# Token mixers: choosing the valid one of two keys before the softmax, and parting its turned probabilities with masks on GpSimd

## The chip, the cores and the metric

One core of a Trainium2 chip runs the whole program. The metric is the device time of one execution in microseconds; for the kernel before it is the median of three runs. Engines are named as in the profile: PE (TensorE matmuls), DVE (VectorE), ACT (ScalarE), POOL (GpSimd), SP (the queue that issues the DMAs).

## The reference

The program is one decoder layer on 2048 tokens: a normalization and one input projection, three token mixers side by side, their gated merge, and a routed expert network. The change lies in the first of the three mixers, attention over a sliding window of 128 places with 8 query heads, 2 key heads of 64 and a sink per head:

```
qb  = q.reshape(B, nb, 128, 2, 4, 64)        # nb = 16 blocks of 128
kb, vb = band(k), band(v)                    # each block beside the block before it: 256 keys
scores = einsum('bnqhgd,bnkhd->bnhgqk', qb, kb) * 64 ** -0.5
diff = 128 + arange(128)[:, None] - arange(256)[None, :]
mask = (diff >= 0) & (diff < 128) & not_pad
scores = where(mask, scores, -1e30)
probs = softmax(concatenate([scores, sink]))[..., :-1]
out = einsum('bnhgqk,bnkhd->bnqhgd', probs, vb)
```

With a window as long as a block, each place j of the 128 has for each query exactly one valid key of two: that of the query's own block where j <= i, that of the block before where j > i. The other two mixers are retention (a state of 4 x 128 x 256 carried from block to block, with rotary queries and keys) and attention to 256 memory tokens.

## The kernel before

`mix_tokens` runs between the input projection and the branch projections. It works on 16 tiles of 128 tokens. Its order is written out by hand for each engine: `pipelined` calls a function `step(a, f, b)` on every engine, with a the tile being prepared (norms, rotation, turned queries), f the tile whose scores are made, and b the tile whose probabilities are turned and whose outputs are made. There are 17 steps: one without b, 14 full ones in a loop, one without a, one with b alone. Engines meet by semaphores only, and each engine takes its instructions strictly in the order written.

PSUM is shared out by hand: `S_ps` (two banks) holds first the memory scores and then, twice, the window scores of four heads; `F1`, `F2` hold turned queries and keys; `O` (two banks) the retention output; `T[0]` and `T[1]` (one bank each) hold, in a fixed sequence of uses, turned probabilities, turned scales, window and memory outputs, the state's increments and the turned retention output.

For four heads at a time, `window_scores(f, u)` (PE) writes a bound of 0 or -1e30 into `S_ps` by a matmul of `keep` (L1269) and adds the scores of 2 x 128 keys (L1275). `window_tops(f, u)` (DVE) takes the maximum over the 256 keys of each head (L1143), scales it (L1146) and takes the minimum with the sinks (L1150). `weigh(f, u)` (ACT) takes the exponential of 256 columns per head with the row sums (L1008). In the next step PE turns the probabilities in sixteen transposes (L1240) in two rounds, `EARLY_PROBS` and `LATE_PROBS`, ACT copies them to `probsT` (L998), and PE multiplies them with the values of both blocks (L1355) to the window output, which DVE scales (`scale_out`, L1157).

The order of DVE in a step is: sums of squares, statistics of the retention output, `window_tops(f, 0)`, the inverse root (a shift trick and three Newton rounds of three small operations, L648 to L657), reciprocal, key and query rotation (L1068 to L1074), `window_tops(f, 1)`, window output, decayed products (L1194), state update (L1200), normalization and gate of the retention output (L1206, L1211), memory output, key rotation, gate and memory maxima. POOL widens two reciprocals (L935, L936) and, once the memory maxima are made, multiplies queries and keys with the rotary tables in four products (L921).

Of the kernel before, what the change touches and what calls it, by code (L numbers as in the profile page):

```python
# [29 lines left out]
P = 128  # L30
# [609 lines left out]
PREPARED = 8  # L640
# [65 lines left out]
def mix_tokens(nc, io, ident, eps, memory, branch):  # L706
# [15 lines left out]
    with ExitStack() as c:  # L722
        def sb(name, cols, n=1):
# [17 lines left out]
        probs, probsT = sb("probs", SWA_H * 2 * P, 2), sb("probsT", SWA_H * 2 * P)  # L741
# [6 lines left out]
        keep, turn_keep = (c.enter_context(nc.sbuf_tensor(f"x_{n}", [P, cols], F32R)) for n, cols in (  # L748
            ("keep", 4 * P), ("turn_keep", P)))
# [26 lines left out]
            (1, 1, 1, 2, 1, 1, 1), (1, 1, 1, 1, 2, 1, 1)))]  # L776
# [18 lines left out]
        widened = sig("widened", 2)  # L795
        stated, aggregated, rscaled, gated = (
# [24 lines left out]

        def window_heads(u):
            return [2 * (2 * u + j) + g for g in range(SWA_KV) for j in range(2)]

        EARLY_PROBS, LATE_PROBS, STATE, MEMORY_PROBS, NORMS = (0, 0), (1, 1), (3, 4), (4, 5), (6, 6)
        WINDOW_OUT, MEMORY_OUT = 2, 5
        WINDOW_SCALE, MEMORY_SCALE = 2, 3
# [3 lines left out]
        def _(sp):  # L831
# [36 lines left out]
            def following_window_values(b):  # L868
                T[0].wait_filled(sp, b.t, WINDOW_OUT)
                load_window_values(b.plus(1))  # L870
# [41 lines left out]
        def _(pool):  # L912
            def prepare(a):
                t, z = a.t, zt[a.i]
                pool.wait_ge(z_in[a.i].sem, z_in[a.i].after(a.r))
                if not is_tile(t, 0):

                    pool.wait_ge(rot_made.sem, rot_made.after(t - 1))
                for x0, dst, tab in ((RQ0, qc, 0), (RQ0, qs, 1), (RK0, kc, 2), (RK0, ks, 3)):
                    table = rope[a.i][:, tab * RET_H * HALF:(tab + 1) * RET_H * HALF]  # L920
                    pool.tensor_tensor(  # L921
                        dst[:].rearrange("p (h a d) -> p h a d", a=2, d=HALF),
                        z[:, x0:x0 + RQ].rearrange("p (h a d) -> p h a d", a=2, d=HALF),
                        heads(table, RET_H).unsqueeze(2).to_broadcast([P, RET_H, 2, HALF]),
                        ALU.mult).then_inc(roped.sem, 1)

            def step(a, f, b):
# [19 lines left out]
        def _(act):  # L947
# [55 lines left out]

            def weigh(f, u):
                act.wait_ge(negated.sem, negated.after(f.t, u + 1))
                for n, h in enumerate(window_heads(u)):
                    cols = slice(h * 2 * P, (h + 1) * 2 * P)
                    act.activation(probs[f.i][:, cols], S_ps[:, n * 2 * P:(n + 1) * 2 * P], ACT.Exp, bias=neg[:, h:h + 1],  # L1008
                                   scale=rstd[f.i][:, h:h + 1], accum_out=rsum[:, h:h + 1]).then_inc(exped.sem, 1)

            def step(a, f, b):
# [10 lines left out]
                if b:  # L1022
                    take_both(b, EARLY_PROBS, probsT, 0)
                if a:
                    open_gate(a)
                if b:
                    take_both(b, LATE_PROBS, probsT, 1024)
                if f:
                    weigh(f, 0)
                    take(F1, t, 2, rkT[:])  # L1030
                    take(F2, t, 1, rqT[:])
                if b:
                    take(T[1], b.t, WINDOW_SCALE, window_scale[:])
                    take(T[1], b.t, MEMORY_SCALE, memory_scale[:])
# [8 lines left out]
                if a:  # L1043
                    take_queries(a)
                    take_key(a)
# [9 lines left out]
        def _(dve):  # L1055
# [51 lines left out]
            def prepare(a):  # L1107
# [9 lines left out]
                dve.tensor_copy(keep[:], masks[:]).then_inc(prepared.sem, 1)  # L1117
                dve.tensor_copy(turn_keep[:], ident[:]).then_inc(prepared.sem, 1)
# [33 lines left out]
            def scale_out(b, n, use, scale, scale_use, at):  # L1152

                dve.wait_ge(o_out[b.i].sem, o_out[b.i].after(b.r - 1))
                T[1].wait_taken(dve, b.t, scale_use)
                T[n].wait_filled(dve, b.t, use)
                dve.tensor_tensor(oT[b.i][:, at * P:(at + 4) * P], T[n].ps[:], scale[:], ALU.mult).then_inc(T[n].taken.sem, 1)  # L1157

            def step(a, f, b):
# [26 lines left out]
                if f:  # L1186
                    window_tops(f, 1)
                    dve.wait_ge(negated.sem, negated.after(t))
                    dve.tensor_tensor(sk[:], sinks[:], neg[:], ALU.add).then_inc(sunk.sem, 1)
                if b:  # L1190
                    scale_out(b, 0, WINDOW_OUT, window_scale, WINDOW_SCALE, 0)
                if f:
                    F2.wait_filled(dve, t, 2)
                    dve.tensor_tensor(inT[:], F2.ps[:, 0:RET_H * P], decayT[:], ALU.mult).then_inc(F2.taken.sem, 1)  # L1194
                if b:
                    for h in range(RET_H):
# [5 lines left out]
                                                 op1=ALU.add).then_inc(region.taken.sem, 1)  # L1202
                    dve.wait_ge(rstd_steps.sem, rstd_steps.after(b.t + 2))
# [8 lines left out]
                    scale_out(b, 0, MEMORY_OUT, memory_scale, MEMORY_SCALE, 12)  # L1212
# [13 lines left out]
            for r in (F1, F2, O, T[0], T[1]):  # L1226
                r.taken.open(dve)
            dve.memset(state[:], 0.0).then_inc(prepared.sem, 1)
# [7 lines left out]
        def _(pe):  # L1236
# [13 lines left out]
            def memory_scores(f):  # L1250

                F1.wait_taken(pe, f.t, 0)
                for h in range(MEM_H):
                    if h % 2 == 0:
                        pe.wait_ge(exped.sem, exped.after(f.t - 1, SWA_H - 2 + h))
# [4 lines left out]
            def window_scores(f, u):  # L1260

                first = 2 * P if is_tile(f.t, 0) else 0
                bound = keep[:, first:first + 2 * P].unsqueeze(1).to_broadcast([P, 2, 2 * P])
                for g in range(SWA_KV):
                    if u == 0:
                        pe.wait_ge(mexped.sem, mexped.after(f.t, 2 * (g + 1)))
                    else:
                        pe.wait_ge(exped.sem, exped.after(f.t, 2 * (g + 1)))
                    pe.matmul(S_ps[:, g * 512:(g + 1) * 512], turn_keep[:], bound, start=True, stop=False)  # L1269
                for j in range(2):  # L1270
                    for n, keys in enumerate((kT[1 - f.i], kT[f.i])):
                        for g in range(SWA_KV):
# [3 lines left out]
                                           keys[rows, :], start=False, stop=j == 1 and n == 1)  # L1276
# [41 lines left out]
            def step(a, f, b):  # L1318
                if b:
# [12 lines left out]
                    turn_both(b, EARLY_PROBS, probs[b.i], 0)  # L1332
# [5 lines left out]
                if b:  # L1338
                    turn_both(b, LATE_PROBS, probs[b.i], 8)
# [4 lines left out]
                if b:  # L1344
                    pe.wait_ge(widened.sem, widened.after(b.t))
                    turn(T[1], b.t, WINDOW_SCALE, cuts(rnorm, 0, 4))

                    pe.wait_ge(vals_in[b.i].sem, vals_in[b.i].after(b.r))
                    T[0].wait_free(pe, b.t, WINDOW_OUT)
                    T[1].wait_taken(pe, b.t, LATE_PROBS[1])  # L1350
                    for h in range(SWA_H):
                        rows = slice((h % 2) * SWA_D, (h % 2 + 1) * SWA_D)
                        for n, v in enumerate((vals[1 - b.i], vals[b.i])):
                            at = (2 * h + n) * P
                            mm = pe.matmul(T[0].ps[rows, (h // 2) * P:(h // 2 + 1) * P], v[:, rows],  # L1355
                                           probsT[:, at:at + P], start=(n == 0), stop=(n == 1))
                    mm.then_inc(T[0].filled.sem, 1)
# [9 lines left out]
                if b:  # L1367
                    turn(T[1], b.t, MEMORY_SCALE, cuts(rnorm, 4, 4))
# [14 lines left out]
                if b:  # L1383
# [1514 lines left out]
```

## Time and profile before

| | us |
|---|---|
| median of 3 runs | 4737.01 |
| lowest, highest | 4736.28, 4743.16 |
| the profiled execution | 4734.41 |
| its span in the profile | 4732.7 |
| PE busy | 4573.0 (97%) |
| DVE busy | 2969.9 (63%) |
| ACT busy | 2178.1 (46%) |
| POOL busy | 429.2 (9%) |

Shares of busy time are means over all stages. The token mixers take the stretch from about 1250 to 1652 us of the span; in it the order of work within one step of 24 us decides, and the timelines of the engines, laid side by side, show it. Busy times of instructions overlap, since an instruction is listed until its last result; from the start of one to the start of the next is what it costs its engine.

### The profile page before, as it was taken

The page shows a single profiled execution, that of the slowest core. Times are in us where ns is not written, and L with a number is a line of the kernel's source. Part 1 is how long each engine was busy: PE and PEld are TensorE (multiplying, and loading weights), DVE is VectorE, ACT ScalarE, POOL GpSimd, SP SyncE. Part 2 cuts the span into 40 slices and gives each one's busy share as a digit, 9 for nine tenths or more (in the row PEclk, how much of TensorE's full clock was granted, in tenths as well). Part 3 has the DMA queues.
Part 4 walks back from the last instruction along what each step waited for, and adds up shares of the span by engine and source line. Part 5 has one row for each costly group of instructions (what it writes and reads, how often), then busy time and mean ns, then how long its engine had stood idle before and what let it go on. Part 6 is the DMA issues. An engine that isn't in the chain of part 4 may idle for free.

```text
span 4732.7 us, 95983 instructions
## 1 busy us (share of the span) xinstructions
PE 4573.0 (97%) x29200; PEld 4200.7 (89%) x29201; DVE 2969.9 (63%) x5648; ACT 2178.1 (46%) x4081; POOL 429.2 (9%) x432
## 2 busy tenths in 40 slices
PE   6999999999899899999699999999999999999998
PEld 5888888888577778878699999999999999999998
DVE  7555565555588744355677777777666656565564
ACT  5222222222377631122366766666555555555454
POOL 0000000000122200012210011011010101010100
PEclk7999999999899999999799999999999999999999
DMA  5332342232444443454467777677666657565664
GB/s 197 108 114 104 116 167 102 105 119 87 159 159 163 151 169 133 141 179 139 144 212 230 225 223 214 211 219 214 190 201 189 204 182 210 177 203 179 182 185 136
DMA packets 571970, 797.71 MB, mean 169 GB/s; under 512 B 51232, under 2 KB 516640, under 8 KB 564896
## 3 DMA queue, kind: packets, MB, share of 16 engines
q1 hardware_dynamic: 548176, 718.01, 45.6%
q0 software_dynamic: 23632, 77.67, 6.9%
q8 instruction: 86, 1.41, 0.1%
q14 instruction: 76, 0.62, 0.0%
HBM read 645.79 MB, written 149.75 MB: 168 GB/s over the span
## 4 chain that ended last, share of the span: by engine, by line
PE 50%; DMA 0%; DVE 0%; issue 0%; ACT 0%; POOL 0%; POOLq 0%; DVEq 0%; ACTq 0%; SPq 0%
PE e_acc L2749 11%; PE e_acc L2750 11%; PE e_acc L2751 11%; PE e_acc L2743 8%; PE e_acc L2744 4%; PE e_xT L2708 2%; PE e_yp L2717 1%; PE e_acc L2747 1%; PE e_acc L2746 1%; DMA e_xg<-h,e_rec_in 0%; DMA e_raw<-in_w_up 0%; DVE e_x_both L2605 0%; DVE e_wlo L2599 0%; ACT e_x_both L2482 0%; DVEq L2323 0%
## 5 line engine op out<-in xcount | busy, mean ns | idle before, releaser
L2599 DVE TENSOR_TENSOR e_wlo<-e_raw,e_whi 128x512 fp32r<-128x512 f32 x1552 | 1051.3, 687 | 502.3 <-ACT e_whi L2475 485.3
L2475 ACT CAST e_whi<-e_raw 128x512 fp32r<-128x512 f32 x1552 | 955.6, 647 | 176.8 <-DMA e_raw<-in_w_up 148.6
L631 PE MATMUL p_acc<-p_hi,a_hi 128*128 128x464 f32 x1792 | 670.7, 374 | 10.2 <-DVE p_lo L521 10.2
L633 PE MATMUL p_acc<-p_hi,a_lo 128*128 128x464 f32 x1792 | 669.7, 374 | 0.0
L632 PE MATMUL p_acc<-p_lo,a_hi 128*128 128x464 f32 x1792 | 667.1, 372 | 0.0
L2749 PE MATMUL e_acc<-e_x_both,e_whi 128*128 128x264 f32 (+6 forms) x2176 | 640.2, 294 | 0.0
L2751 PE MATMUL e_acc<-e_x_both,e_whi 128*128 128x264 f32 (+6 forms) x2176 | 637.4, 293 | 0.0
L2750 PE MATMUL e_acc<-e_x_both,e_wlo 128*128 128x264 f32 (+6 forms) x2176 | 637.3, 293 | 0.0
L2749 PE MATMUL e_acc<-e_ahi,e_whi 128*128 128x264 f32 (+11 forms) x2048 | 595.7, 291 | 0.3 <-DVE e_alo L2645 0.3
L2751 PE MATMUL e_acc<-e_alo,e_whi 128*128 128x264 f32 (+11 forms) x2048 | 584.8, 286 | 0.0
L2750 PE MATMUL e_acc<-e_ahi,e_wlo 128*128 128x264 f32 (+11 forms) x2048 | 584.5, 285 | 0.0
L2743 PE MATMUL e_acc<-e_x_both,e_whi 128*128 128x464 f32 (+4 forms) x1680 | 564.3, 384 | 4.1 <-DVEq L2667 2.6
L473 ACT CAST p_hi<-p_raw 128x928 fp32r<-128x928 f32 x192 | 176.7, 969 | 626.2 <-PE p_acc L633 626.2
L2744 PE MATMUL e_acc<-e_x_both,e_wlo 128*128 128x232 f32 (+4 forms) x1680 | 458.7, 273 | 0.0
L2749 PEld LDWEIGHTS e_acc<-e_x_both,e_whi 128*128 128x128 f32 x2176 | 409.6, 188 | 0.0
L2750 PEld LDWEIGHTS e_acc<-e_x_both,e_wlo 128*128 128x128 f32 x2176 | 409.6, 188 | 0.0
L2751 PEld LDWEIGHTS e_acc<-e_x_both,e_whi 128*128 128x128 f32 x2176 | 409.5, 188 | 0.0
L2749 PEld LDWEIGHTS e_acc<-e_ahi,e_whi 128*128 128x128 f32 x2048 | 388.0, 189 | 0.5 <-DVE e_wlo L2599 0.5
L2750 PEld LDWEIGHTS e_acc<-e_ahi,e_wlo 128*128 128x128 f32 x2048 | 388.1, 189 | 0.0
L2751 PEld LDWEIGHTS e_acc<-e_alo,e_whi 128*128 128x128 f32 x2048 | 387.5, 189 | 0.0
L631 PEld LDWEIGHTS p_acc<-p_hi,a_hi 128*128 128x128 f32 x1792 | 337.1, 188 | 50.0 <-issue 10.5
L633 PEld LDWEIGHTS p_acc<-p_hi,a_lo 128*128 128x128 f32 x1792 | 337.0, 188 | 42.2
(353 smaller groups left out, 7729.0 us busy)
## 6 DMA issues: line engine op xcount, KB each, us to landing
e_raw<-in_w_up SPq DMA_DIRECT2D x1040, 256.0 KB, 3.2
e_raw<-in_w_down SPq DMA_DIRECT2D x512, 256.0 KB, 4.1
p_raw<-in_w_in SPq DMA_DIRECT2D x64, 928.0 KB, 4.6
z<-p_z SPq DMA_DIRECT2D x32, 928.0 KB, 4.0
z<-p_u SPq DMA_DIRECT2D x32, 928.0 KB, 3.9
b_gates<-z SPq DMA_DIRECT2D x16, 1536.0 KB, 7.2
oT<-x_oT SPq DMA_DIRECT2D x16, 1024.0 KB, 9.7
b_raw<-oT SPq DMA_DIRECT2D x15, 1024.0 KB, 9.7
```

The costliest lines, as they stand in the source:

```text
L473: act.copy(w_hi[slot(b, j)][:, ks, :], operand[j][:, ks, :]).then_inc(hi_made.sem, 1)
L631: pe.matmul(out, a_hi[:, j, at], hi[:, k, :], start=k == 0, stop=False)
L632: pe.matmul(out, a_hi[:, j, at], lo[:, k, :], start=False, stop=False)
L633: mm = pe.matmul(out, a_lo[:, j, at], hi[:, k, :], start=False, stop=k == HALF_K - 1)
L2475: act.copy(held(w_hi, u), loaded(u)).then_inc(hi_made.sem, 1)
L2599: dve.tensor_tensor(held(w_lo, u), loaded(u), held(w_hi, u).bitcast(F32), ALU.subtract).then_inc(lo_made.sem, 1)
L2708: mm = pe.transpose(xT[:, k * P:(k + 1) * P], xg[i][:, k * P:(k + 1) * P], ident[:])
L2743: pe.matmul(wide, whi, both, start=k == 0, stop=False)
L2744: mm = pe.matmul(out, wlo, hi[:, k, 0:width], start=False, stop=False)
L2749: pe.matmul(out, whi, hi[:, k, 0:width], start=k == 0, stop=False)
L2750: pe.matmul(out, wlo, hi[:, k, 0:width], start=False, stop=False)
L2751: mm = pe.matmul(out, whi, lo[:, k, 0:width], start=False, stop=k == KD - 1)
```

## The change

The scores of the two blocks are no longer masked by a bound; for each place the valid one of the two is chosen. ACT copies the scores of the earlier block to `chosen` (in tile 0 a constant of -1e30), DVE's `copy_predicated` writes the scores of the own block over them where j <= i, and maxima and exponentials run over 128 instead of 256 columns per head. The next step turns 8 blocks of probabilities instead of 16; POOL multiplies the turned blocks with two 0/1 masks into `thenT` (the keys of the block before) and `nowT` (the own). The bound's matmuls go. The order changes with it: the window output's products move behind the turned memory queries and probabilities, both scales are turned together, the state update moves ahead of `window_tops(f, 1)`, `open_gate` on ACT moves behind the exponentials, both `scale_out` stand behind the gate, and POOL's `part(b)` stands between the query and the key products. The load of the next window values now waits for the window output at its new place.

```diff
         def _(pool):
+            def part(b):
+                for region, t, use in both(b, PROBS):
+                    cols = slice(512 * (region is T[1]), 512 * (region is T[1]) + 512)
+                    region.wait_taken(pool, t, use)
+                    for dst, mask in ((thenT, earlier_keys), (nowT, own_keys)):
+                        pool.tensor_tensor(heads(dst[:, cols], 4), heads(nowT[:, cols], 4),
+                                           mask.unsqueeze(1).to_broadcast([P, 4, P]), ALU.mult).then_inc(parted.sem, 1)
...
-                    prepare(a)
+                    rotate_queries(a)
+                if b:
+                    part(b)
+                if a:
+                    rotate_keys(a)
...
         def _(act):
+            def take_earlier(f, u):
+                out = by_key_head(chosen[u])
+                if is_tile(f.t, 0):
...
+                else:
+                    act.wait_ge(scored.sem, scored.after(f.t, u + 2))
+                    act.copy(out, scores_of(0)).then_inc(based.sem, 1)
...
                 if b:
-                    take_both(b, EARLY_PROBS, probsT, 0)
-                if a:
-                    open_gate(a)
-                if b:
-                    take_both(b, LATE_PROBS, probsT, 1024)
+                    take_both(b, PROBS, nowT, 0)
                 if f:
-                    weigh(f, 0)
+                    take_earlier(f, 0)
                     take(F1, t, 2, rkT[:])
                     take(F2, t, 1, rqT[:])
...
                 if f:
-                    weigh(f, 1)
-                    act.wait_ge(sunk.sem, sunk.after(t))
-                    act.activation(sk[:], sk[:], ACT.Exp).then_inc(sk_exped.sem, 1)
+                    take_earlier(f, 1)
+                    weigh(f, 0)
...
             def window_tops(f, u):
                 dve.wait_ge(scored.sem, scored.after(f.t, u + 2))
-                dve.tensor_reduce(of_pair(mx[:], u), S_ps[:].rearrange("p (g j k) -> p g j k", g=SWA_KV, j=2), AX,
-                                  ALU.max).then_inc(maxed.sem, 1)
+                dve.wait_ge(based.sem, based.after(f.t, u + 1))
+                stand(dve, idle)
+                dve.copy_predicated(by_key_head(chosen[u]),
+                                    in_tile.bitcast(I32).unsqueeze(1).unsqueeze(1).to_broadcast([P, SWA_KV, 2, P]),
+                                    scores_of(1)).then_inc(selected.sem, 1)
+                dve.wait_ge(selected.sem, selected.after(f.t, u + 1))
+                dve.tensor_reduce(of_pair(mx[:], u), by_key_head(chosen[u]), AX, ALU.max).then_inc(maxed.sem, 1)
...
             def window_scores(f, u):
-                first = 2 * P if is_tile(f.t, 0) else 0
-                bound = keep[:, first:first + 2 * P].unsqueeze(1).to_broadcast([P, 2, 2 * P])
-                for g in range(SWA_KV):
-                    if u == 0:
-                        pe.wait_ge(mexped.sem, mexped.after(f.t, 2 * (g + 1)))
-                    else:
-                        pe.wait_ge(exped.sem, exped.after(f.t, 2 * (g + 1)))
-                    pe.matmul(S_ps[:, g * 512:(g + 1) * 512], turn_keep[:], bound, start=True, stop=False)
+                if u == 0:
+                    pe.wait_ge(mexped.sem, mexped.after(f.t))
+                else:
+                    pe.wait_ge(selected.sem, selected.after(f.t, 1))
...
                 if a:
                     turn_queries(a)
                 if b:
+                    pe.wait_ge(vals_in[b.i].sem, vals_in[b.i].after(b.r))
+                    T[WINDOW].wait_free(pe, b.t, OUTS[WINDOW])
+                    pe.wait_ge(parted.sem, parted.after(b.t))
+                    for h in range(SWA_H):
+                        rows, cols = slice((h % 2) * SWA_D, (h % 2 + 1) * SWA_D), slice(h * P, (h + 1) * P)
+                        for n, (v, weights) in enumerate(((vals[1 - b.i], thenT), (vals[b.i], nowT))):
+                            mm = pe.matmul(T[WINDOW].ps[rows, (h // 2) * P:(h // 2 + 1) * P], v[:, rows],
+                                           weights[:, cols], start=(n == 0), stop=(n == 1))
+                    mm.then_inc(T[WINDOW].filled.sem, 1)
```

## Rows read from the trace of the kernel before

**Rows 1.** Stage windows: busy us of each engine, PEclk, DMA share, GB/s.
```profile
1420.00:1480.00 60.00, 57.17 (x476) 48.26 (x475) 47.81 (x136) 43.27 (x110) 19.41 (x16) 1.00 0.53 184
```

**Rows 2.** Timeline of PE over one step: start, us, instruction, count, idle before.
```profile
1443.21 0.59 PE L1326 MATMUL o_ps<-x_z,x_inT 128*128 128x256 f32 x2
...
1446.66 1.04 PE L1240 MATMUL t_ps<-ident,x_probs 128*128 128x128 f32 x8
1447.45 0.71 PE L1269 MATMUL scores_ps<-x_keep,x_turn_keep 128*128 128x512 f32 x2
1448.10 1.16 PE L1275 MATMUL scores_ps<-x_kT,x_qT 64*128 64x128 f32 x16
...
1451.66 2.02 PE L1355 MATMUL t_ps<-x_probsT,x_vals 128*64 128x128 f32 x32
1453.61 0.73 PE L1269 MATMUL scores_ps<-x_keep,x_turn_keep 128*128 128x512 f32 x2
...
1458.07 2.00 PE L1376 MATMUL t_ps<-x_z,x_rkn 128*128 128x256 f32 x8 [0.68 <-DVE x_oT L1157]
...
1465.57 1.89 PE L1256 MATMUL scores_ps<-mkT,x_mqT 128*128 128x256 f32 x8
1467.30 0.59 PE L1326 MATMUL o_ps<-x_z,x_inT 128*128 128x256 f32 x2
```

**Rows 3.** Timeline of DVE over the same step.
```profile
1445.51 0.68 DVE L1061 TENSOR_REDUCE x_ss<-x_sq 128x4 f32<-128x512 f32 x1
...
1449.31 1.22 DVE L1143 TENSOR_REDUCE x_mx<-scores_ps 128x4 f32<-128x1024 f32 x1 [0.48 <-PE scores_ps L1275]
...
1450.76 0.16 DVE L1150 TENSOR_TENSOR x_neg<-x_mx,x_nsinks 128x4 f32<-128x4 f32 x1
...
1451.32 0.18 DVE L652 TENSOR_TENSOR x_root<-x_rstd 128x18 f32<-128x18 f32 x1
...
1453.85 0.42 DVE L1074 TENSOR_TENSOR x_rqn<-x_qs,x_qc 128x256 f32<-128x256 f32 x1
1455.48 1.22 DVE L1143 TENSOR_REDUCE x_mx<-scores_ps 128x4 f32<-128x1024 f32 x1 [1.21 <-PE scores_ps L1275]
...
1459.24 1.61 DVE L1200 SCALAR_TENSOR_TENSOR x_state<-x_state,t_ps 128x256 f32<-128x256 f32 x4 [0.63 <-PE t_ps L1376]
...
1462.70 1.23 DVE L1211 TENSOR_TENSOR x_rnorm<-x_rnorm,x_gate 128x1024 f32<-128x1024 f32 x1
1464.33 0.69 DVE L1157 TENSOR_TENSOR x_oT<-t_ps,x_sq 128x512 f32<-128x512 f32 x1 [0.40 <-PE t_ps L1389]
```

**Rows 4.** Timeline of POOL: the first and last of four products of that step.
```profile
1445.10 1.27 POOL L921 TENSOR_TENSOR x_qc<-x_z,x_rope 128x512 f32<-128x512 f32 x1 [1.04 <-DVE x_mneg L1104]
...
1448.79 1.28 POOL L921 TENSOR_TENSOR x_ks<-x_z,x_rope 128x512 f32<-128x512 f32 x1
```

**Rows 5.** Timeline of ACT: copies of turned probabilities in that step.
```profile
1447.30 1.07 ACT L998 COPY x_probsT<-t_ps 128x512 f32<-128x512 f32 x2
```

**Rows 6.** Timelines of POOL, then of DVE, in the prologue.
```profile
1231.49 1.26 POOL L921 TENSOR_TENSOR x_kc<-x_z,x_rope 128x512 f32<-128x512 f32 x1
1232.71 1.45 POOL L921 TENSOR_TENSOR x_ks<-x_z,x_rope 128x512 f32<-128x512 f32 x1
...
1231.63 1.40 DVE L1073 TENSOR_TENSOR x_rqn<-x_qc,x_qs 128x256 f32<-128x256 f32 x1 [2.74 <-POOL x_qs L921]
1232.95 1.49 DVE L1074 TENSOR_TENSOR x_rqn<-x_qs,x_qc 128x256 f32<-128x256 f32 x1
```

**Rows 7.** Timeline of PE in the first step: two waits.
```profile
1262.11 0.50 PE L1269 MATMUL scores_ps<-x_keep,x_turn_keep 128*128 128x512 f32 x1 [1.45 <-ACT x_probs L1008]
...
1270.48 1.11 PE L1240 MATMUL f_ps<-ident,x_z 128*128 128x128 f32 x4 [2.61 <-ACT x_mqT L965]
```

**Rows 8.** Windows of 1 us in the first step: PE busy, PEclk, DMA.
```profile
1270.00:1271.00 1.00, 0.52 (x3) 0.68 0.00 0
...
1273.00:1274.00 1.00, 1.00 (x5) 0.61 0.81 122
```

More of the change, by code:

```diff
@@ L747, in mix_tokens @@
         masks = sb("masks", 4 * P)
-        keep, turn_keep = (c.enter_context(nc.sbuf_tensor(f"x_{n}", [P, cols], F32R)) for n, cols in (
-            ("keep", 4 * P), ("turn_keep", P)))
+        in_tile, never, earlier_keys, own_keys = (masks[:, n * P:(n + 1) * P] for n in range(4))
         sinks, nsinks, wq, wk, wm = sb("sinks", SWA_H), sb("nsinks", SWA_H), sb("wq", 1), sb("wk", 1), sb("wm", 1)
@@ L912, in _, with rotate_queries, rotate_keys, rotate @@
         def _(pool):
-            def prepare(a):
-                t, z = a.t, zt[a.i]
+            def rotate_queries(a):
                 pool.wait_ge(z_in[a.i].sem, z_in[a.i].after(a.r))
-                if not is_tile(t, 0):
-                    pool.wait_ge(rot_made.sem, rot_made.after(t - 1))
-                for x0, dst, tab in ((RQ0, qc, 0), (RQ0, qs, 1), (RK0, kc, 2), (RK0, ks, 3)):
+                if not is_tile(a.t, 0):
+                    pool.wait_ge(rot_made.sem, rot_made.after(a.t - 1))
+                rotate(a, ((RQ0, qc, 0), (RQ0, qs, 1)))
+            def rotate_keys(a):
+                rotate(a, ((RK0, kc, 2), (RK0, ks, 3)))
+            def rotate(a, parts):
+                z = zt[a.i]
+                for x0, dst, tab in parts:
                     table = rope[a.i][:, tab * RET_H * HALF:(tab + 1) * RET_H * HALF]
@@ L1044, in step @@
                     take_queries(a)
+                if f:
+                    weigh(f, 1)
+                    act.wait_ge(sunk.sem, sunk.after(t))
+                    act.activation(sk[:], sk[:], ACT.Exp).then_inc(sk_exped.sem, 1)
+                if a:
+                    open_gate(a)
                     take_key(a)
@@ L1185, in step @@
                     rotate_queries(a)
[L1186 to L1194, printed above, removed]
                 if b:
@@ L1202, in step @@
                                                  op1=ALU.add).then_inc(region.taken.sem, 1)
+                if f:
+                    window_tops(f, 1)
+                    dve.wait_ge(negated.sem, negated.after(t))
+                    dve.tensor_tensor(sk[:], sinks[:], neg[:], ALU.add).then_inc(sunk.sem, 1)
+                if f:
+                    F2.wait_filled(dve, t, 2)
+                    dve.tensor_tensor(inT[:], F2.ps[:, 0:RET_H * P], decayT[:], ALU.mult).then_inc(F2.taken.sem, 1)
+                if b:
                     dve.wait_ge(rstd_steps.sem, rstd_steps.after(b.t + 2))
@@ L1275, in window_scores @@
                             mm = pe.matmul(S_ps[:, at:at + P], qT[f.i][rows, (2 * u + j) * P:(2 * u + j + 1) * P],
-                                           keys[rows, :], start=False, stop=j == 1 and n == 1)
+                                           keys[rows, :], start=True, stop=True)
                 mm.then_inc(scored.sem, 1)
@@ L1345, in step @@
                     pe.wait_ge(widened.sem, widened.after(b.t))
[L1346 to L1357, printed above, removed]
+                    turn(T[WINDOW], b.t, SCALES[WINDOW], cuts(rnorm, 0, 4))
+                    turn(T[MEMORY], b.t, SCALES[MEMORY], cuts(rnorm, 4, 4))
                 if f:
@@ L1418, in mixer_constants @@
     mask = np.where((gap >= 0) & (gap < P), 0.0, NEG).astype(f)
-    first = np.where(kj < P, f(NEG), mask).astype(f)
     grow = np.tile(np.exp((pos[:, None] + 1) * lg[None, :]), (TILES, 1))[:, :, None]
@@ L1425, in mixer_constants @@
         "decayT": low.reshape(P, RET_H * P).astype(f),
-        "masks": np.concatenate([mask, first], axis=1),
+        "masks": np.concatenate([mask[:, 0:P], np.full((P, P), NEG, f), (qi > kj[:, 0:P]).astype(f),
+                                 (qi <= kj[:, 0:P]).astype(f)], axis=1),
     }
```

61 lines of the change are left out of this document (35 added, 26 removed).

## The prediction

> **What bounds the kernel now.** I read the page first: its slices show which stretches are short of PE work, and the token mixers are one of them. Only there does the change touch anything. In steady state PE is listed busy for 57.17 of 60 us at full granted clock [rows 1], but matmuls are pipelined, so I went on to the timelines, engine by engine, over one step. A step has one period: the output products of two successive tiles start at 1443.21 and 1467.30, so it is 24.09 us long [rows 2]. There are 16 tiles, hence 14 such steps, a first step without an older tile, and two closing ones. PE does not wait long anywhere; the longest wait in the step is 0.68 us ahead of the state products [rows 2], on DVE. DVE works in a fixed order through the step, with gaps of the order of 1 us ahead of its second reduction of scores [rows 3]. POOL makes four rotary products in a row, spaced 1.23 us, which end at 1450.07, before DVE's small operations of two SBUF inputs in the softmax, which cannot come ahead of the reduction's end (1449.31 plus 1.22) [rows 3, 4]. So today POOL and DVE hardly meet. I therefore ask of the new order: which of DVE, PE, POOL and ACT is late where. All times below with a plus are us after the step's first output product (1443.21 in the rows).
>
> **Removed from PE and ACT.** Both bound matmuls go: the first stands from 1447.45 to the scores at 1448.10, so 0.65 us, twice a step [rows 2]. Eight of sixteen turns of probabilities go, as much as the eight between 1446.66 and 1447.45, some 0.8 us [rows 2]. ACT loses two of four 512-column copies, 0.54 us each, [rows 5], and its eight exponentials halve in width; it gains two 512-column copies (`take_earlier`), so about nothing in sum. PE is left with some 2.1 us less work a step. That would be the gain if PE alone set the period, but it already has waits, so the new order has to be walked.
>
> **Added to DVE, without POOL.** Turns end and the scores start at +4.24 instead of +4.89; scores take 1.21 us to reach DVE (1448.10 to 1449.31) [rows 2, 3], now ACT first, at +5.5. ACT's copy is put at 0.59 (0.54 to the next one, [rows 5], and a release), so DVE starts `copy_predicated` at +6.1. No row shows that operation. Nearest are a 512-column PSUM and SBUF product, 0.69 us, and the 1024-column reduction, 1.22 us [rows 3]: I take 0.69, since it too streams 512 columns out of PSUM, and keep 1.22 as the upper bound and the 256-column product's 0.42 as the lower; a gain is excluded, for the operation is new. The reduction is halved, 128x512 from SBUF at 0.68 instead of 1.22 [rows 3]. The two together: 1.37 against 1.22, dearer by 0.15, twice. The first small operation then comes at +7.5.
>
> From there today's spacing runs: the minimum follows 0.19 later, and from it (1450.76) to the end of the last query rotation (1453.85 plus 0.42) are 3.5 us [rows 3]. With nothing in the way the state update would start at +11.2. PE will have made the state products by then: today it starts them at +14.86 [rows 2], and two bound matmuls (1.3), eight turns (0.8), the wait (0.7) and the 32 window products (1.95, 1451.66 to the next bound matmul) [rows 2] no longer stand ahead of them: about +9.9, and 1.17 more until DVE can read them [rows 2, 3]. So DVE sets that point.
>
> **Added to POOL, and what it collides with.** `part` is four products of 128x512 from SBUF, shaped like the rotary ones: 1.23 us each, 4.9 in all [rows 4]. They start when ACT has copied the first turned probabilities, about +4.9 (the copies start at 1447.30 and take half of 1.07 each) [rows 5]. The two query rotations are over by then: +1.89 and two of 1.23 [rows 4]. So POOL's starts are +4.9, 6.1, 7.4, 8.6 for the masks and 9.8, 11.1 for the key rotations, which are moved behind them; it is busy to +12.3. POOL has cover by the count of time: the parted probabilities are wanted by PE only for the window products, now behind the turned memory queries and probabilities, past +14.
>
> But the trace shows what POOL and DVE do to each other. In the prologue POOL starts a rotary product at 1231.49; DVE starts a rotation with two SBUF inputs at 1231.63, and that takes 1.40 us instead of 0.42; the next POOL product, listed at 1.45 instead of 1.26, goes in between, and DVE's second rotation again takes 1.49 [rows 6]. Each waits until the other's instruction is over, and they alternate, one for one. At +7.5 DVE comes with exactly such operations: scaling of the maxima, their minimum with the sinks, nine Newton operations, key, two rotations, all with two SBUF inputs. The first waits for the third mask (+8.6), the second for the fourth (+9.8), the first Newton operation for the first key product (+11.1), the second for the second (+12.3, with DVE's insertions +12.5). Seven Newton operations and what follows remain: from the first Newton operation to the end of the last rotation are 2.95 us today (1451.32 to 1454.27) [rows 3], of which two, 0.4, are done: 2.5. The state update starts at +15.0 instead of +11.2. That is 3.8 us of waiting that stands in no queue but DVE's own, and everything that follows is queued behind it on DVE: state, second maxima, decayed products, normalization, gate, both scalings.
>
> The Trainium skill, SBUF — State Buffer, section "Who interferes with whom", goes further than those rows: it lists copies and `tensor_scalar` in their two-port modes among what contends with GpSimd. By it the three small `tensor_scalar` ahead of the Newton operations would block too and the state update start at about +15.6, an estimate that makes the step 0.6 us longer and the whole 4768; no row of the trace shows such a meeting.
>
> **The rest of the step, on DVE and then PE.** State and normalization: from 1459.24 to the gate at 1462.70, 3.46 us, in one piece today and in two pieces later [rows 3]. Second maxima: 0.69 + 0.68 + 0.23 (1449.31 plus 1.22 to the minimum at 1450.76) + 0.4 for minimum and sinks, 2.0. Decayed products 0.69, gate 1.23, window scaling 0.69, then from the start of the memory scaling over the last turns to the memory scores 1.24 (1464.33 to 1465.57), and 1.73 to the next output products [rows 2, 3]. In sum 15.0 + 3.46 + 2.0 + 0.69 + 1.23 + 0.69 + 1.24 + 1.73 = 26.0 us against 24.09: 1.9 us longer. Fourteen steps: +27. PE's work hides under it with about 0.8 us to spare (window and memory products end near +22, the memory scaling starts near +23).
>
> **First and last steps.** In the first step PE waits 1.45 and 2.61 us for ACT's wide exponentials and for the memory queries behind them [rows 7]; the scores now wait only for the choice, and there is no `part`: I take 4 us off, bounds 2 and 5. The two last steps have fewer POOL products and no key rotation; I take nothing, within 1 either way.
>
> **Sum.** +27 - 4 = +23 on the profiled execution of 4734.4 us (span 4732.7), 4757; that execution lies 2.6 below the median of the runs before, 4737.0, so 4760 for the median, +0.5%. Bounds: state update at +14.4 to +15.6 (POOL half a product, 0.6, earlier or later); `copy_predicated` up to 0.53 dearer, on the path in the second choice alone, since in the first POOL's end sets the time. That is 1.3 to 3.0 us a step, 18 to 42 in fourteen, less 5 to 2 for the first: +13 to +40, 4750 to 4777.
>
> **Rivals.** (1) Faster: the small operations get through, because the port is given up between POOL's pieces or an operation of a few columns needs none of it. Then the state update starts at +11.2, the step is 22.2 us, 1.85 shorter, and 14 of these and the first step give -30: 4707. It decides on whether the maxima's scaling, behind a POOL mask, takes 0.16 or about 1 us. For it: the rows show blocking for 256 columns, not for 4. Against: both rotations there were held to the end of POOL's instruction. 0.15. (2) The change moves time but the sides cancel: POOL's masks start a product earlier or the block costs half, the step stays within 0.5 us: 4733 to 4745. 0.09. (3) PE's clock. DVE's delay leaves PE without work from about +11.9 to +15.8. In the first step PE waits for 2.61 us until 1270.48 [rows 7]; the granted clock is 0.68 over 1270 to 1271 and 0.61 over 1273 to 1274 [rows 8], means of stretches in which it falls to, or stands on, the 1.2 GHz level. If it falls in each step and lasts over the window and memory products (2 us each at the full clock [rows 2]), they cost 4 more, 0.8 of it hidden, in perhaps most steps: 2.5 on average, 14 of these +35: 4795. 0.08; a short fall is hidden. The Trainium skill, TensorE: Matmul & The Clock Gate, Part 1, says that throttled is the default and activity releases it, which would make this case dearer if PE is idle more often; the rows here show one such stretch only.
>
> **How the numbers follow.** The forecast has 0.68. The range runs from 4735 to 4790: it takes in rival 2 and part of rival 3 and leaves out 0.15 for rival 1 and some 0.05 above. What can be told from no change is 0.2%, 9.5 us. Slower by more: 0.68 + 0.08 = 0.76; within: 0.09; faster by more: 0.15.
>
> **What would show it.** Right: DVE's scaling of maxima and minimum, and the first Newton operations, listed at about 1 us instead of 0.16 to 0.18 in each step, POOL's masks right ahead of them, a step near 26 us, and PE idle ahead of the turned memory probabilities, on DVE. Wrong: these stay at 0.16, and the step is near 22 us; or `copy_predicated` takes other than 0.6 to 1.2 us; or PE's granted clock in the stage is below 1.00 and window products are listed long.

## The result, and the profile after

The changed kernel takes 4776.69 us (median; 4776.04 to 4779.56), against 4737.89 us for the kernel before on the same chip: a ratio of 1.0081, 95% interval 1.0069 to 1.0093. It is slower by 0.8%, or 38.8 us, where +23 was forecast.

The page of after, its span and engines (busy us, share of the span, instructions), then the same stage window as [rows 1]:

```profile
span 4774.3 us, 95635 instructions
...
PE 4568.3 (96%) x29008; PEld 4211.9 (88%) x29009; DVE 3026.0 (63%) x5678; ACT 2173.0 (46%) x4081; POOL 507.1 (11%) x496
```
```profile
1420.00:1480.00 60.00, 49.00 (x358) 43.60 (x359) 51.70 (x124) 35.29 (x90) 24.24 (x20) 0.85 0.39 134
```

In the stage PE's busy time falls from 57.17 to 49.00 of 60 us and its granted clock from 1.00 to 0.85, while DVE and POOL are busier. PE does less, and its longest wait in a step is now one of 4.07 us for DVE (below), where it was 0.68 [rows 2].

The loss can be counted in steps. One step is the distance between the starts of two successive memory maxima on DVE (the reduction into `mmx`). Before, the first is 22.06 us and the other fourteen 24.11 on average; after, 17.70 and 27.24. That is 14 x 3.12 = +43.7 and -4.4. From the last memory maxima to the end of the kernel is 2 us more. The sum, 41.3, is the difference of the spans (4774.3 less 4732.7 is 41.6) but for 0.3 ahead of the first memory maxima; the medians differ by less because the profiled execution of before lies 3.5 us under the median of its runs here, and that of after 0.7 under its own.

The timeline of DVE in one step of after (start, us, instruction, idle before it and its releaser). The step's first output product starts at 1460.51 and the next one at 1487.67; it answers to [rows 3]:

```profile
1466.86 0.75 DVE L1186 COPY_PREDICATED x_chosen<-x_masks,scores_ps 128x512 f32<-128x512 int32 x1 [0.73 <-ACT x_chosen L1042]
1467.64 0.69 DVE L1190 TENSOR_REDUCE x_mx<-x_chosen 128x4 f32<-128x512 f32 x1
1468.37 0.65 DVE L1192 SCALAR_TENSOR_TENSOR x_mx<-x_mx,x_rstd 128x4 f32<-128x4 f32 x1
1469.05 1.19 DVE L1196 TENSOR_TENSOR x_neg<-x_mx,x_nsinks 128x4 f32<-128x4 f32 x1
1470.16 0.15 DVE L1222 TENSOR_SCALAR x_ss<-x_mva 128x4 f32<-128x4 f32 x1
1470.24 1.25 DVE L1136 TENSOR_SCALAR x_ss<-x_ss 128x14 f32<-128x14 f32 x1
1471.52 1.19 DVE L648 TENSOR_SCALAR x_rstd<-x_ss 128x18 int32<-128x18 int32 x1
1472.74 0.18 DVE L652 TENSOR_TENSOR x_root<-x_rstd 128x18 f32<-128x18 f32 x1
...
1475.60 1.40 DVE L1237 SCALAR_TENSOR_TENSOR x_state<-x_state,t_ps 128x256 f32<-128x256 f32 x4
...
1481.41 1.23 DVE L1256 TENSOR_TENSOR x_rnorm<-x_rnorm,x_gate 128x1024 f32<-128x1024 f32 x1
1482.63 0.69 DVE L1203 TENSOR_TENSOR x_oT<-t_ps,x_sq 128x512 f32<-128x512 f32 x1
1484.71 0.69 DVE L1203 TENSOR_TENSOR x_oT<-t_ps,x_sq 128x512 f32<-128x512 f32 x1 [1.39 <-PE t_ps L1427]
```

POOL in the same step, against [rows 4]; the first line is the four masks in a row:

```profile
1465.26 4.96 POOL L946 TENSOR_TENSOR x_probsT<-x_probsT,x_masks 128x512 f32<-128x512 f32 x4 [0.46 <-ACT x_probsT L1028]
1470.18 1.27 POOL L934 TENSOR_TENSOR x_kc<-x_z,x_rope 128x512 f32<-128x512 f32 x1
1471.42 1.26 POOL L934 TENSOR_TENSOR x_ks<-x_z,x_rope 128x512 f32<-128x512 f32 x1
```

The same operations in the kernel before, besides those of [rows 3]:

```profile
1450.57 0.16 DVE L1146 SCALAR_TENSOR_TENSOR x_mx<-x_mx,x_rstd 128x4 f32<-128x4 f32 x1
1450.91 0.17 DVE L1093 TENSOR_SCALAR x_ss<-x_ss 128x14 f32<-128x14 f32 x1
1451.11 0.18 DVE L648 TENSOR_SCALAR x_rstd<-x_ss 128x18 int32<-128x18 int32 x1
```

Read them side by side. Four DVE operations of 4 to 18 columns are listed at 0.65, 1.19, 1.25 and 1.19 us; before, they took 0.16 to 0.18. With masks 1.23 us apart, the third ends at about 1468.98 and the fourth at 1470.22, and the key products at 1471.45 and 1472.68. The four long operations end at 1469.02, 1470.24, 1471.49 and 1472.71, each within 0.05 us of a product of POOL. The small `tensor_scalar` between them (L1222) falls where one product of POOL ends and the next begins, and takes 0.15. The first Newton operation (L652) comes 4.37 us after the scaling of the maxima (L1192) has started (4.35 to 4.59 in the fourteen steps); in the kernel before this stretch is 0.76.

PE in the same step, against [rows 2], and PE's granted clock in windows of 1 us (busy, clock, DMA share, GB/s):

```profile
1470.44 1.89 PE L1405 MATMUL t_ps<-x_z,x_rkn 128*128 128x256 f32 x8
1476.40 1.97 PE L1287 MATMUL t_ps<-ident,x_mprobs 128*128 128x128 f32 x8 [4.07 <-DVE x_state L1237]
1478.16 1.06 PE L1287 MATMUL f_ps<-ident,x_z 128*128 128x128 f32 x4
1479.15 3.44 PE L1419 MATMUL t_ps<-x_probsT,x_vals 128*64 128x128 f32 x32
1482.52 2.05 PE L1427 MATMUL t_ps<-x_mprobsT,mv 128*128 128x128 f32 x16
```
```profile
1474.00:1475.00 1.00, 0.00 (x0) 1.00 0.81 315
1475.00:1476.00 1.00, 0.00 (x0) 0.66 0.32 127
1476.00:1477.00 1.00, 0.60 (x3) 0.50 0.00 0
...
1481.00:1482.00 1.00, 1.00 (x13) 0.50 0.00 0
1482.00:1483.00 1.00, 1.00 (x13) 0.93 0.00 0
```

PE has its state products done and stands idle for 4.07 us, until DVE's state update, which is late. In that idle stretch the granted clock falls to 0.50, the 1.2 GHz level, and it is back only in the window from 1482. The turns and the window products between run at half speed: 3.44 us for the window products instead of 2.02 [rows 2]. So the second of DVE's two scalings (the last two rows of DVE) waits 1.39 us for PE. Over the whole kernel, the waits of that line:

```profile
its engine sat idle before it (us, times) until:
  PE t_ps L1427: 20.3, 16
```

### The profile page after: what moved, and what is told of

It reads as the page before. It is cut to its first block, busy times and chain, and to the rows that moved or that the text cites. A ratio compares the mean times of both kernels' runs of the same rounds, so it can differ in the third digit from the quotient of the medians.

```text
span 4774.3 us, 95635 instructions
## 1 busy us (share of the span) xinstructions
PE 4568.3 (96%) x29008; PEld 4211.9 (88%) x29009; DVE 3026.0 (63%) x5678; ACT 2173.0 (46%) x4081; POOL 507.1 (11%) x496
## 4 chain that ended last, share of the span: by engine, by line
PE 50%; DMA 0%; DVE 0%; issue 0%; ACT 0%; POOL 0%; POOLq 0%; DVEq 0%; ACTq 0%; SPq 0%
PE e_acc L2787 11%; PE e_acc L2788 11%; PE e_acc L2789 11%; PE e_acc L2781 8%; PE e_acc L2782 4%; PE e_xT L2746 2%; PE e_yp L2755 1%; PE e_acc L2785 1%; PE e_acc L2784 1%; DMA e_xg<-h,e_rec_in 0%; DVE e_x_both L2643 0%; DMA e_raw<-in_w_up 0%; ACT e_x_both L2520 0%; DVE e_wlo L2637 0%; DVEq L2361 0%
```

## The experiments

The theory was that of the prediction: DVE's small operations are held by POOL's products, one for one, and DVE's delay passes into the step. The rivals were that the lengthening comes from elsewhere in the change, that the clock accounts for it, or that the mere presence of work on POOL does.

**Without the masks.** `part` is not called; both products of the window read the unparted probabilities.

```diff
-                if b:
-                    part(b)
...
-                    pe.wait_ge(parted.sem, parted.after(b.t))
+                    for region, bt, use in both(b, PROBS):
+                        region.wait_taken(pe, bt, use)
-  ... ((vals[1 - b.i], thenT), (vals[b.i], nowT))
+  ... ((vals[1 - b.i], nowT), (vals[b.i], nowT))
```

> The changed kernel without the four masks on POOL; PE multiplies the unparted turned probabilities with both blocks of values, so the window output is not the reference's. Steps are 27.2 us with masks, 24.1 in the kernel before. Theory (port): POOL's last product is over before DVE's first small operation with two SBUF inputs; scaling of maxima, minimum and the small tensor_scalar are listed at 0.15 to 0.17 again, the state update starts near +11.3 instead of +15.1, PE's clock stays at 1.00, the step is 22.2 us, the whole 4776.7 - 14 x 5.0 = 4707 (4700 to 4714). Rival (choice and new order are dear in themselves, copy_predicated at 0.75, ACT's copy ahead of it): step 25 or more, whole 4745 or more.

4687.43 us (ratio 0.9889, 0.9873 to 0.9906); mean step 22.13. The timeline of DVE in a step that starts its output products at 1449.21:

```profile
1457.08 0.16 DVE L1190 SCALAR_TENSOR_TENSOR x_mx<-x_mx,x_rstd 128x4 f32<-128x4 f32 x1
1457.28 0.16 DVE L1194 TENSOR_TENSOR x_neg<-x_mx,x_nsinks 128x4 f32<-128x4 f32 x1
...
1460.91 1.41 DVE L1235 SCALAR_TENSOR_TENSOR x_state<-x_state,t_ps 128x256 f32<-128x256 f32 x4
```

Scaling and minimum are back at 0.16, and the state update starts at +11.7 instead of +15.1 (+11.5 in every second step). All the rest of the change is in this kernel, so that rest makes the step 2.0 us shorter, and the masks with what they bring make it 5.1 longer. The whole came out 20 us under the expected 4707 and outside its range (4700 to 4714). The steps account for 14 x 1.98 + 4.3 = 32 of a span that is 46 us shorter than that of the kernel before. The other 14 or so lie behind the mixers, where the kernel works on from another window output: it runs 28576 matmuls, the changed kernel 29008, and all 432 that are missing are of the routed expert network (384 into `e_acc`, 24 turns of its input and 24 of its output), which the edit does not touch. That they are the whole 14 us is inferred. This kernel is therefore read by its steps.

**The keys' products late.** All four masks stay; the two key products wait on POOL until DVE has rotated the queries.

```diff
                 if a:
+                    if f:
+                        pool.wait_ge(rot_made.sem, rot_made.after(a.t, 2))
                     rotate_keys(a)
```

> The changed kernel, only that POOL's two key products wait until DVE has made the two query rotations. Theory (port): the masks still end near +9.9 and still hold two small DVE operations, the key products hold none; state update near +13.2, step 24.2 us if PE's clock stays up, 25 if it falls in some steps, whole 4735 to 4750. Rival (the clock alone makes the steps long, or the masks alone do): either no change (4777) or a gain of less than 1 us a step.

4731.02 us (0.9983, 0.9973 to 0.9992), mean step 23.82: eight steps of 23.5 to 23.7, at a granted clock of 1.00, and six of 24.0 to 24.2, at 0.93. The whole is 4 us under the expected range. DVE:

```profile
1447.04 0.65 DVE L1194 SCALAR_TENSOR_TENSOR x_mx<-x_mx,x_rstd 128x4 f32<-128x4 f32 x1
1447.72 1.19 DVE L1198 TENSOR_TENSOR x_neg<-x_mx,x_nsinks 128x4 f32<-128x4 f32 x1
1448.84 0.16 DVE L1224 TENSOR_SCALAR x_ss<-x_mva 128x4 f32<-128x4 f32 x1
```

Two products fewer on POOL at that time, two held operations fewer on DVE. One added wait takes 3.4 us off the step of the changed kernel, the clock's part included.

**PE kept busy.** 28 turns of the identity, whose result nobody reads, where PE is idle, behind a wait for the buffer that they write; nothing else is changed.

```diff
+                    if a:
+                        F1.wait_taken(pe, a.t, 0)
+                        for n in range(28):
+                            pe.transpose(F1.ps[:, n % 4 * P:(n % 4 + 1) * P], ident[:], ident[:])
                     turn_both(b, MEMORY_PROBS, mprobs[b.i], 0)
```

> The changed kernel with 28 idle transposes of the identity (3 us) on PE ahead of the turned memory probabilities, where it waits 4 us for DVE's state update; their result is overwritten. Theory: the fall of the granted clock to the 1.2 GHz level is what doubles the window products (3.3 us against 2.0) and makes DVE's memory scaling wait 1.35 us for PE; with the clock kept up the step is 26.0 us, whole 4776.7 - 14 x 1.2 = 4760 (4755 to 4764), state update still at +15.1. Rival (the memory scaling waits for the new order of PE, not for its clock): within 3 us of 4777.

4760.8 us (1.0044, 1.0027 to 1.0061), mean step 25.84. PE's added turns and DVE's scalings, now two in a row with no wait between (x2), and the window of ten steps (columns as in [rows 1]); over the same window the changed kernel shows a granted clock of 0.87:

```profile
1449.16 1.28 DVE L1203 TENSOR_TENSOR x_oT<-t_ps,x_sq 128x512 f32<-128x512 f32 x2
...
1465.14 3.28 PE L1412 MATMUL f_ps<-ident 128*128 128x128 f32 x28 [0.60 <-ACT x_mqT L995]
```
```profile
1300.00:1600.00 300.00, 276.36 (x2293) 240.20 (x2293) 268.24 (x631) 192.83 (x501) 143.12 (x118) 1.00 0.45 154
```

The clock stays at the 2.4 GHz level and the step is 1.40 us shorter, while DVE's four operations are held as before (the stretch from scaling to first Newton operation is 4.36 here too). So the step of the changed kernel has two separate losses, the hold and the clock. The Trainium skill, TensorE: Matmul & The Clock Gate, Part 1, calls the throttled clock the default and says that activity releases it; the pair of kernels agrees.

**Work on POOL that reads nothing.** Late keys, and in place of the masks five memsets over the same tile.

```diff
...
-                    for dst, mask in ((thenT, earlier_keys), (nowT, own_keys)):
-                        pool.tensor_tensor(...).then_inc(parted.sem, 1)
+                for n in range(5):
+                    if n:
+                        pool.wait_ge(parted.sem, parted.after(b.t, n))
+                    stand(pool, idle)
+                    pool.memset(thenT, 0.0).then_inc(parted.sem, 1)
...
```

> As the run with late key products, but the four masks are replaced by five memsets of 128x1024 on POOL, about as long (0.94 us each by the rows of such memsets), which write SBUF and read none; the output is not the reference's. Theory (port, and it is POOL's reading that is in the way): no small DVE operation is held, state update near +11.3, step 22.2 us, whole 4707 (4700 to 4714). Rival (POOL occupied until +9.9 is what costs, by late parted probabilities or by its writes): as the run with late key products, 4735 to 4750.

4718.31 us (0.9956, 0.9939 to 0.9972), mean step 23.33, in most steps 23.0 and 23.2 by turns: between the two expectations. DVE, then POOL:

```profile
1444.77 0.16 DVE L1195 SCALAR_TENSOR_TENSOR x_mx<-x_mx,x_rstd 128x4 f32<-128x4 f32 x1
1444.97 0.16 DVE L1199 TENSOR_TENSOR x_neg<-x_mx,x_nsinks 128x4 f32<-128x4 f32 x1
1445.05 0.36 DVE L1225 TENSOR_SCALAR x_ss<-x_mva 128x4 f32<-128x4 f32 x1
1445.12 0.30 DVE L1139 TENSOR_SCALAR x_ss<-x_ss 128x14 f32<-128x14 f32 x1
1445.52 1.00 DVE L648 TENSOR_SCALAR x_rstd<-x_ss 128x18 int32<-128x18 int32 x1
```
```profile
1444.43 0.95 POOL L948 MEMSET x_probsT<- 128x1024 f32 x1 [0.15 <-POOL x_probsT L948]
1445.54 0.95 POOL L948 MEMSET x_probsT<- 128x1024 f32 x1 [0.15 <-POOL x_probsT L948]
```

Neither theory had it. Scaling and minimum, with two SBUF inputs, run at 0.16 in the middle of a memset; the `tensor_scalar` operations, with one, do not, and the last ends where the memset ends. So these runs show two kinds of meeting: two-input operations are held by a POOL operation that reads SBUF, `tensor_scalar` by one that only writes it as well. The Trainium skill, SBUF — State Buffer, section "Who interferes with whom", states the first outright, and of `tensor_scalar` that it can enter modes with two ports, which contend with GpSimd; the trace agrees on the first, and on the second in that such operations are held (their mode is in no row).

**The masks' number of products in the old order.** The kernel before, with four more products of the rotary shape on POOL between queries and keys, whose results are overwritten.

```diff
-                for x0, dst, tab in ((RQ0, qc, 0), (RQ0, qs, 1), (RK0, kc, 2), (RK0, ks, 3)):
+                for x0, dst, tab, n in ((RQ0, qc, 0, None), (RQ0, qs, 1, None), *extra, (RK0, kc, 2, 4 if extra else None), ...
```

> The kernel before, unchanged but for four more POOL products per tile, copies of its key product, between the query and the key products; nobody reads them. Theory (port): POOL is busy to about +11.8, meets the maxima's scaling at +7.4, and four small DVE operations are held; DVE comes to its second reduction near +15 instead of +12.3 (today with 1.2 us to spare), the step is about 2.6 us longer, whole 4738 + 14 x 2.6 = 4774 (4765 to 4782). Rival (POOL is off the path, what costs is the rest of the change): 4738 within 5.

4798.44 us (1.0122, 1.0105 to 1.0139), mean step 28.00. DVE and PE:

```profile
1452.44 1.02 DVE L1151 SCALAR_TENSOR_TENSOR x_mx<-x_mx,x_rstd 128x4 f32<-128x4 f32 x1
...
1453.57 1.25 DVE L1181 TENSOR_SCALAR x_ss<-x_mva 128x4 f32<-128x4 f32 x1
...
1454.93 1.24 DVE L648 TENSOR_SCALAR x_rstd<-x_ss 128x18 int32<-128x18 int32 x1
1456.21 1.20 DVE L652 TENSOR_TENSOR x_root<-x_rstd 128x18 f32<-128x18 f32 x1
...
1462.94 3.46 PE L1381 MATMUL t_ps<-x_z,x_rkn 128*128 128x256 f32 x8 [3.35 <-DVE x_oT L1162]
```

Four operations held, in a kernel that has nothing else of the change. The step grows by 3.9 us where 2.6 was expected, and the whole is 16 us over the expected range. PE idles 3.35 us ahead of the state products, and these take 3.46 instead of 2.00 [rows 2], as at a lower clock (0.94 over 1300 to 1600). The clock was left out of this expectation as of the prediction. Its windows step by step part the two: in five of the fourteen the granted clock is 1.00, and these take 26.7 to 27.1 us, 2.6 to 3.0 more than before; in the other nine it is 0.88 or 0.94, and they take 27.9 to 29.4. PE was not kept busy in the old order.

**Half the masks.** With P the unparted probabilities and M their part on the tile's own keys, the sum earlier x (P - M) + own x M equals earlier x P + (own - earlier) x M. So two masks suffice, and one difference of 128x128 values.

```diff
-                    for dst, mask in ((thenT, earlier_keys), (nowT, own_keys)):
-                        pool.tensor_tensor(heads(dst[:, cols], 4), heads(nowT[:, cols], 4), ...
+                    pool.tensor_tensor(heads(nowT[:, cols], 4), heads(thenT[:, cols], 4), own_keys ...
+                pool.tensor_tensor(step_vals[:], vals[b.i][:], vals[1 - b.i][:], ALU.subtract)
...
-  ... ((vals[1 - b.i], thenT), (vals[b.i], nowT))
+  ... ((vals[1 - b.i], thenT), (step_vals, nowT))
```

> The changed kernel with two masks instead of four: ACT copies the turned probabilities unparted, POOL makes only the part of the own block, and PE multiplies the whole with the earlier values and the part with the difference of the two blocks' values, which POOL makes (128x128). Theory (port): POOL ends near +10.2, one small DVE operation held by the difference, two by the key products; state update near +13, step 24 us, whole 4725 to 4742. Rival (only the order matters): 4770 or more.

4731.12 us (0.998, 0.997 to 0.9989), mean step 24.21. In a step whose POOL runs the two masks (1446.53, 2.51 us), the difference (1449.01, 0.45 us) and the keys' products right behind, DVE's scaling and minimum are held, by the two key products. The expectation had the difference hold one more; it is over at 1449.46, ahead of the scaling:

```profile
1449.65 1.06 DVE L1194 SCALAR_TENSOR_TENSOR x_mx<-x_mx,x_rstd 128x4 f32<-128x4 f32 x1
1450.74 1.20 DVE L1198 TENSOR_TENSOR x_neg<-x_mx,x_nsinks 128x4 f32<-128x4 f32 x1
```

**Half the masks, and the keys' products late.** Both edits together.

> As the run with two masks, and the key products wait until DVE has made the query rotations. Theory (port): at most the difference (about 0.4 us) meets a small DVE operation; state update near +11.6, PE's clock at 1.00, step 22.5 us, whole 4710 (4702 to 4718), faster than the kernel before by 0.6%. Rival: PE, with its products behind ACT's copies, sets the step at 23.5 or more, 4725 or more.

4703.64 us, ratio to the kernel before 0.9917 (0.9901 to 0.9934): faster than both kernels, with what the change saves and nothing held. DVE and POOL in a step that starts at 1451.71:

```profile
1459.59 0.16 DVE L1196 SCALAR_TENSOR_TENSOR x_mx<-x_mx,x_rstd 128x4 f32<-128x4 f32 x1
...
1463.41 1.41 DVE L1241 SCALAR_TENSOR_TENSOR x_state<-x_state,t_ps 128x256 f32<-128x256 f32 x4
```
```profile
1463.58 1.28 POOL L935 TENSOR_TENSOR x_kc<-x_z,x_rope 128x512 f32<-128x512 f32 x1 [4.19 <-DVE x_rqn L1121]
```

The row of POOL is the first key product, behind an idle stretch of 4.19 us: POOL is through with the masks and the difference at 1459.38, 0.2 us ahead of the scaling, and starts again behind DVE's query rotation. The state update is at +11.7, the mean step 22.24, the granted clock 1.00 over 1300 to 1600. The late keys have a price in the first step, 18.87 us instead of 17.79 in the kernel with half the masks alone.

**All of them in one table.** The stretch runs from the start of the maxima's scaling to that of the first Newton operation on DVE. The shortest step is that of the later thirteen. The third column is 22.00, the shortest step without masks, plus what the stretch is longer than 0.76. The last column counts the steps, of fourteen, in which the granted clock is under 1.00.

| kernel of the new order | stretch | 22.00 + stretch - 0.76 | shortest step | mean of fourteen | clock under 1.00 |
|---|---|---|---|---|---|
| without masks | 0.76 | 22.00 | 22.00 | 22.13 | 0 |
| half masks, late keys | 0.77 | 22.01 | 22.02 | 22.24 | 1 |
| memsets, late keys | 1.77 | 23.01 | 23.02 | 23.33 | 2 |
| four masks, late keys | 2.27 | 23.51 | 23.53 | 23.82 | 6 |
| half masks | 2.69 | 23.93 | 23.94 | 24.21 | 4 |
| four masks, PE kept busy | 4.37 | 25.61 | 25.62 | 25.84 | 0 |
| the change (four masks) | 4.37 | 25.61 | 26.88 | 27.24 | 14 |

The first row is the measure of the others. In the next five the shortest step is the step without masks plus DVE's waiting, to 0.02 us: the hold goes into the step at its full length. Only the changed kernel has more, and PE kept busy takes that away. The means lie above for two reasons: the steps in which the clock falls, and a swing of 0.2 us from step to step at a clock of 1.00 too (22.01 and 22.23 without masks), which was not looked into. Where PE waits 4.1 to 4.5 us for the state update, in the changed kernel, the clock falls in every step; where it waits 2.4 to 2.6 (half masks) or 2.0 to 2.2 (four masks, late keys), in four and six of fourteen.

## Why the prediction was right or wrong

**Direction and place: right.** It forecast slower by a step of 26.0 us, through four of DVE's small operations that POOL holds. Four are held, and the state update starts at +15.09 where +15.0 was forecast. The experiments with fewer or later products show that this is the cause: the step follows the number of held operations.

**Which ones are held: half right.** Scaling and minimum, as forecast; but then two `tensor_scalar` ahead of the Newton operations, where the prediction took the first two Newton operations. It changed little. The masks start at +4.75 where +4.9 was taken (its rows give +4.6), POOL was done by +12.2, some 0.3 earlier than forecast, and nine Newton operations remained instead of seven, 2.86 us from the first to the state update instead of 2.5. The estimate by the page of the Trainium skill, SBUF — State Buffer (state update at +15.6), named three `tensor_scalar`, of which two are held, but its time did not come about: the hold ends with POOL's last product, whichever operation meets it.

**Removed work and the first step: right, in part by errors that cancel.** Without masks the step is 22.13, where rival 1's sum gave 22.2; there the scaling comes at +7.9 and the state update at +11.5 to +11.7, later than the +7.5 and +11.2 of the sum, and the rest is shorter by about as much. In the changed kernel this delay does not count, since POOL's end sets the time. The count for the state products comes to +10.1 and not to the +9.9 that stands there (14.86 less 4.75); they start at +9.93, and DVE never waits for them. The first step is 4.36 us shorter, where 4 was taken. `copy_predicated` takes 0.75 and 0.72 us, near the 0.69 chosen and far under the bound of 1.22. The two closing steps, put at nothing within 1, cost 2.4: from the last memory maxima to the first matmul behind the mixers are 51.7 us against 49.3.

**From the state update to the end of the step: right but for one wait.** To the gate it is 5.81 us instead of 6.15; from the memory scaling to the next output products 2.96 instead of 2.97. Between them stands the wait of 1.39 us that the sum didn't have: 26.04 + 0.09 - 0.34 + 1.39 = 27.18, and the step shown is 27.16.

**The clock: the step that failed.** The prediction saw that PE would be idle for 4 us (4.07 in the rows), put a fall of the clock in most steps at 0.08 only, and wrote that a short fall is hidden, with 0.8 us to spare. Its own sign of being wrong came true: the granted clock of the stage is 0.85 and the window products are listed at 3.44. The fall comes in step after step: DVE waits 16 times at this line, 20.3 us in all. From the turned memory probabilities at 1476.40 to the memory products at 1482.52 PE now needs 6.12 us, where the same turns and window products at full clock take some 3.4 (0.97 for eight turns, 0.45 for four, 1.95 for the window products). So 2.75 are lost; 1.36 of them are hidden, more than the 0.8 that was thought, and 1.39 stand in the step. Rival 3 had the mechanism and a price of 2.5 a step, because it let the fall last over the memory products too; these are back at 2.05. In the sum: 1.40 x 14 = 20 us for the clock, less 3 because the step without it is 25.84 and not 26.04; with 2 at the end of the kernel this is the difference of 19 us between the 4757 forecast for the profiled execution and its 4776. That +38.8 still lies within the sum's own bounds, +13 to +40, is luck: the terms from which these were made came out near their middle, and what carried the time to the upper end is the clock, which stood in the sum at nothing.

The rows for it were at hand: the first step of before has an idle stretch of 2.61 us and a granted clock of 0.61 in the windows behind it [rows 7, 8]. A forecast that leaves PE without work for 4 us in each step should have taken that fall as its likeliest case, and priced it by the work behind it less the slack. Over the turns and window products that is 2.75 less 0.8, or about 2 a step and 27 in all, and so 4787: nearer than 4760, and too high by the slack that was undercounted.

**Still open.** That the 14 us behind the mixers, in the kernel without masks, are the matmuls missing from the expert network is inferred from their number. With half the masks alone some steps last up to 25.0 us, and with four masks and late keys up to 24.2. These are the steps in which the granted clock is 0.92 to 0.93, and no others; PE was not kept busy in these kernels to test it.

## What to carry to other kernels

Before work is moved to an idle POOL, lay its products beside DVE's small operations in time: an operation with two SBUF inputs, or a `tensor_scalar`, that comes during one is held to the end of that product, here up to 1.25 us for 4 to 18 columns, and in the serial chain of this kernel all of it went into the period. The work need not be taken back for it; POOL can be made to wait: one wait that moved two products behind DVE's chain took 3.4 us off the mean step here. And where a delay leaves PE idle, count it twice: once as the wait, and once for PE's next work at the lower clock, less its slack (here 2.75 us less 1.36).

## What was not expected of the hardware

An int32 `tensor_scalar` of 18 columns took 1.00 us beside a memset on POOL, and operations with two SBUF inputs, shortly before and beside another memset, 0.16.

Exponentials of half the width gained ACT little: on 128 columns they are spaced 0.48 to 0.49 us in the changed kernel (in the step shown they start at 1470.28, 1470.77, 1471.25 and 1471.73), and on 256 columns 0.54 to 0.56 in the kernel before (1450.96, 1451.52, 1452.06 and 1452.60).
